# A decoder block on one Trainium2 core: the opening's table load, spare matmuls, and a new order of the first loads

## The chip, the cores and the metric

The kernel runs on one core of one Trainium2 chip. The core has a matrix engine (TensorE, in the profile PE, with its weight loads as PEld), VectorE (DVE), ScalarE (ACT), GpSimd (POOL), and SyncE (SP), which here issues all transfers (DMAs) between the chip's memory and the core's own. The engines run side by side and wait for one another on semaphores; each runs its own instructions strictly in the order in which they are written. The metric is the time of one execution on the device in microseconds (us).

## The reference: what is computed

One decoder layer over 256 tokens of width 2048, all in float32:

```
h = rmsnorm(x, g_pre_mix[l])
proj = h @ w_in[l]
nq, nkv, ngate, rq, rk, rv, rg, mq, bg = jnp.split(proj, pts, axis=-1)
y_a = nsa_attention(q_a, kv_a, gate_a, tbl, ...)
y_b = retention(q_r, k_r, v_r) * jax.nn.silu(rg)
mem_n = rmsnorm(mem, g_mem[l])
mkv = (mem_n @ w_mem_kv[l])
y_c = memory_attention(mq, mkv[:, :, 0], mkv[:, :, 1])
merged = bgate_0 * (y_a @ w_br_nsa[l]) + bgate_1 * (y_b @ w_br_ret[l]) + bgate_2 * (y_c @ w_br_mem[l])
x = x + rmsnorm(merged @ w_o[l], g_post_mix[l])
h2 = rmsnorm(x, g_pre_ffn[l])
...
```

The change touches only the first 75 us: the projection of x to the memory queries `mq`, the norm's factors, the gates' columns `ngate`, the first step of the bias table (`tbl`, made of `rel_bias`), and the first projection of `mem` to keys.

## The kernel before

**Tiles.** x is held by feature: 16 tiles of 128 features by 256 tokens. Weights come in chunks of 512 KB (128 partitions by 1024 numbers), four chunks to a quad; a quad is 256 output columns of one projection. To keep float32's precision on fast matmuls every operand is split in a high part and a low part, and each product is three matmuls: high by high, high by low, low by high. A quad is so 4 chunks of 24 matmuls with 256 columns each (L1361 to L1363, in `chunk_t`).

**How a chunk goes.** SP loads it into `wraw` (semaphore `loaded`), ScalarE copies it to `whi` (`hi`, L589), VectorE subtracts and writes `wlo` (`lo`, L861, semaphore `lo_done`), TensorE multiplies (`pe_done`). There are four buffers for chunks. SP loads a chunk of the next quad when VectorE has made the low part of the chunk that lay there; ScalarE writes `whi` again when TensorE is done with it. On ScalarE and VectorE `ahead(q)` means: the chunks of quad q + 1.

**The opening.** Quads 0 to 3 are the memory queries. Quads 4 to 7 (phase "mk") are the keys of `mem`, loaded by a loop on SP. During quads 0 and 1 ScalarE and VectorE also split x (L613, L892), square it (L606) and fold the squares (`fold`, L899, L903, L904). TensorE sums them over features (`token_sums`, L1526) after the second chunk of quad 1; VectorE and GpSimd make 1/rms (L909, L489, L913); TensorE spreads it to rows at the end of quad 1 (`rstd_to_rows`, L1533); VectorE copies these rows (`rows_out`, L919) and scales the finished banks with them (`by_column`, L871). The same is then done for `mem` during quads 2 and 3.

**The bias table.** TensorE makes one row per head from `rel_bias` (L1544, 384 columns); VectorE copies them out of the bank (L938, semaphore `s_rbc`); SP stores them, repeated, to a buffer in the chip's memory (L380, 1536 KB, semaphore `s_scr`), and reads them back with a shift for each partition into `tables` (L384, 1024 KB). The tables are first used by the sparse attention, far behind the opening.

**Order.** It is written out by hand for each engine. SP is one queue: what stands behind a wait on it is issued after that wait. In program order it holds: gains; four pieces of x and of quad 0, in turn; `eye`; quad 1; small constants and the gates' columns; quad 2; the four pieces of `mem`; two small loads; the wait for `s_rbc` and the store; quad 3; the wait for `s_scr` and the tables; then the loop for quads 4 and on.

Of the kernel before, what the change touches and what calls it, by code (L numbers as in the profile page):

```python
# [135 lines left out]
def build(nc, x, w_in, cmp_w1_k, cmp_w2_k, cmp_w1_v, cmp_w2_v, rel_bias,  # L136
# [3 lines left out]
    with ctx:  # L140
# [3 lines left out]
        def sem(name):  # L144
            return ctx.enter_context(nc.semaphore(name))
# [42 lines left out]
        s_pe2, s_oh, s_tab, s_tab2 = sem("w2_in"), sem("onehot_in"), sem("bias_tables_in"), sem("retention_tables_in")  # L188
        s_gpost = sem("post_gain_in")

        s_half, s_neg, s_pad, s_one = sem("half_const"), sem("masked_row"), sem("pads_zero"), sem("ones")


        s_ssq, s_sq, s_var, s_rstd = sem("squares"), sem("group_squares"), sem("mean_square"), sem("rstd")
# [120 lines left out]
        def rows(w, k0, col, n=GW, kt=CK):  # L315

            return w[0, k0 * P:(k0 + kt) * P, :].rearrange("(k p) n -> p k n", p=P)[:, :, bass.ds(col, n)]
# [3 lines left out]
        def _(sp):  # L321
            def quad(q, src, dst=lambda c: wraw[:, c]):

                for c in range(4):
                    if q:

                        sp.wait_ge(lo_done, 4 * (q - 1) + c + 1)
                    sp.dma_start(dst(c), src(c)).then_inc(loaded[c], 16)
# [33 lines left out]
            for c in range(4):  # L362
                sp.dma_start(arena[:, 1024 * c:1024 * (c + 1)], l_x[:, 1024 * c:1024 * (c + 1)]).then_inc(s_xt[c], 16)
                sp.dma_start(wraw[:, c], rows(w_in, 4 * c, C_MQ)).then_inc(loaded[c], 16)
            sp.dma_start(eye[:, :], c_eye[:, :]).then_inc(s_eye, 16)
            quad(1, lambda c: rows(w_in, 4 * c, C_MQ + GW))
            sp.dma_start(stack[:, :], c_stack[:, :]).then_inc(s_oh, 16)
            sp.dma_start(work[0:BUCKETS, W_RB:W_RB + P].rearrange("r (b h) -> r b h", b=COPIES),
                         rel_bias[:, :].unsqueeze(1).to_broadcast([BUCKETS, COPIES, HEADS])).then_inc(s_oh, 16)
            sp.dma_start(work[0:BUCKETS + 1, 1024:1024 + REL], c_onehot[:, :]).then_inc(s_oh, 16)  # L370
            sp.dma_start(wgr[:, :, :], rows(w_in, 0, C_NG, 24, KT)).then_inc(s_wg, 16)
            sp.dma_start(w2[:, 0], cmp_w2_k[0].rearrange("(k p) n -> p k n", p=P)).then_inc(s_pe2, 16)
            sp.dma_start(w2[:, 1], cmp_w2_v[0].rearrange("(k p) n -> p k n", p=P)).then_inc(s_pe2, 16)
            quad(2, lambda c: rows(w_in, 4 * c, C_MQ + 2 * GW))
            for c in range(4):
                sp.dma_start(arena[:, 4096 + 1024 * c:4096 + 1024 * (c + 1)], l_mem[:, 1024 * c:1024 * (c + 1)]).then_inc(s_mt_in[c], 16)
            sp.dma_start(conv[:, :, :].rearrange("p a n -> p (a n)"), l_conv[:, :]).then_inc(s_conv, 16)
            sp.dma_start(peT[:, :, :].rearrange("p a n -> p (a n)"), l_pe[:, :]).then_inc(s_pe2, 16)
            sp.wait_ge(s_rbc, 1)
            sp.dma_start(bass.AP(scratch.tensor, 0, [[REL, P], [P * REL, P // COPIES], [1, REL]]),  # L380
                         work[:, W_ROW:W_ROW + REL].unsqueeze(1).to_broadcast([P, P // COPIES, REL])).then_inc(s_scr, 16)
            quad(3, lambda c: rows(w_in, 4 * c, C_MQ + 3 * GW))
            sp.wait_ge(s_scr, 16)
            sp.dma_start(tables[:, :].rearrange("p (h n) -> p h n", h=HEADS),  # L384
                         bass.AP(scratch.tensor, P - 1, [[HEADS * REL - 1, P], [REL, HEADS], [1, S]])).then_inc(s_tab, 16)
# [88 lines left out]
        def _(pool):  # L474
            nc.gpsimd.memset(half, -0.5).then_inc(s_half, 1)
            pool.wait_ge(s_half, 1)
            nc.gpsimd.memset(ones, 1.0).then_inc(s_one, 1)
            pool.wait_ge(s_one, 1)
            nc.gpsimd.memset(work[BUCKETS:BUCKETS + 1, W_RB:W_RB + P], MASKED).then_inc(s_neg, 1)
            pool.wait_ge(s_neg, 1)  # L480

# [84 lines left out]
        def _(act):  # L566
# [41 lines left out]
            def tiles_hi(dst, n, c):  # L608

                act.wait_ge((s_xt, s_mt_in)[n][c], 16)  # L610
                for p in range(2):
                    for k in (4 * c + 2 * p, 4 * c + 2 * p + 1):
                        e = nc.scalar.activation(dst[:, k, :], by_feature(n)[:, k, :], ACT.Copy,  # L613
                                                 scale=gain[:, n * KT + k:n * KT + k + 1])
                    e.then_inc(s_trh, 1)

            act.wait_ge(s_gain, 16)
            for c in range(4):
                tiles_hi(h_hi, 0, c)
                hi(0, c)  # L620
            for c in range(4):
                square(0, c)
# [216 lines left out]
        def _(dve):  # L839
# [94 lines left out]
            V.tensor_scalar(st[:, 28:30], st[:, 38:40], 0.5, None, ALU.mult)  # L934
            rows_out(0)
            by_column(0, 0, arena[:, A_MQ:A_MQ + 512], 0, 1.0 / math.sqrt(MD), (), late=())
            dve.wait_ge(s_br, 1)
            V.tensor_copy(work[:, W_ROW:W_ROW + REL], ps[4][:, 0:REL]).then_inc(s_rbc, 1)  # L938
            by_column(1, 1, arena[:, A_MQ + 512:A_MQ + 1024], 0, 1.0 / math.sqrt(MD), (0, 1, 2))
            for c in range(4):  # L940
                tiles_lo(m_hi, m_lo, 1, c)
# [3 lines left out]
                    ahead(2, (2 * (c - 2), 2 * (c - 2) + 1))  # L945
            fold_rest()
            by_column(2, 0, arena[:, A_MQ + 1024:A_MQ + 1536], 0, 1.0 / math.sqrt(MD), (), 5, ())
            dve.wait_ge(s_gp, 1)
            V.tensor_tensor(work[0:48, W_SIG:W_SIG + S], ps[7][0:48, 0:S], rstd_rows(0)[0:48], ALU.mult).then_inc(s_gc, 1)
            mean_square(1)  # L950
# [399 lines left out]
        def _(pe):  # L1350
# [169 lines left out]

            def token_sums(n):

                pe.wait_ge(s_one, 1)
                pe.wait_ge(s_fold, n + 1)
                for t in range(TT):
                    e = T.matmul(ps[2 + n][:, t:t + 1], squared(0)[:, P * t:P * (t + 1)], ones[:, 0:1], start=True, stop=True)  # L1526
                e.then_inc(s_col, 1)
# [8 lines left out]

            for free in (m_o, a_s):
                pe.sem_inc(free, 1)
            quad(chunk_t, 0, 0, 0, H, tiles_ready=(s_trl, 0))
            quad(chunk_t, 1, 1, 0, H, {1: lambda: token_sums(0), 3: lambda: rstd_to_rows(0)})  # L1540

            pe.wait_ge(s_oh, 48)
            pe.wait_ge(s_neg, 1)
            T.matmul(ps[4][:, 0:REL], work[0:BUCKETS + 1, W_RB:W_RB + P],  # L1544
                     work[0:BUCKETS + 1, 1024:1024 + REL], start=True, stop=True).then_inc(s_br, 1)
            quad(chunk_t, 2, 5, 0, H)

            pe.wait_ge(s_wgl, 1)
            for k in range(KT):
# [341 lines left out]
```

## Time and profile before

| | us |
|---|---|
| median of 3 runs | 1728.15 (1727.6 to 1729.83) |
| profiled execution | 1727.3 |
| its span, first to last instruction | 1725.1 |
| TensorE busy | 1701.1 |
| VectorE, ScalarE, GpSimd busy | 1096.6, 818.3, 48.9 |

All times in the profile are in us from the span's start. A row of a timeline gives start, length, engine, line, operation, the tiles out<-in and their shapes; xN means that N such instructions in a row are merged. In brackets stands how long the engine was idle before it and what ended that. Matmuls are pipelined: the length of one includes its drain, so the distance of two starts, not the length, is what one costs. A row on a transfer gives its size and the time from its issue to its landing.

### The profile page before, as it was taken

How to read it: one execution, taken by the hardware profiler on the slowest of the kernel's cores; microseconds unless marked ns; L12 is line 12 of the kernel's file. 1: busy time of each engine (PE TensorE's matmuls, PEld its weight loads, DVE VectorE, ACT ScalarE, POOL GpSimd, SP SyncE). 2: the span in 40 equal slices, each digit the busy share in tenths (PEclk: the TensorE clock that was granted, in tenths of full speed). 3: DMA queues.
4: the chain of work that ended last, by engine and by line, in shares of the span. 5: the costliest groups of instructions: out<-in, count | busy, mean ns of one | idle time of the engine just before them, and what ended most of it. 6: DMA issues, size and time to landing. Idle time of an engine off the chain costs nothing.

```text
span 1725.1 us, 26360 instructions
## 1 busy us (share of the span) xinstructions
PE 1701.1 (99%) x9590; PEld 1493.8 (87%) x9590; DVE 1096.6 (64%) x1444; ACT 818.3 (47%) x1103; POOL 48.9 (3%) x51
## 2 busy tenths in 40 slices
PE   7999999999999999999999999999999999999997
PEld 6998999999888888888888888888888888888886
DVE  6645567666575554554565677676776676676777
ACT  7433345444434444444444565454454455454453
POOL 1000000000040000000000000000000000000000
PEclk9999999999999999999999999999999999999999
DMA  9756478444655666666557465656665665656654
GB/s 298 225 187 183 135 221 253 143 125 144 209 169 171 196 195 195 218 194 192 189 182 242 161 190 189 195 187 190 190 191 186 193 194 185 194 187 191 195 181 137
DMA packets 245992, 327.79 MB, mean 190 GB/s; under 512 B 12907, under 2 KB 167308, under 8 KB 245388
## 3 DMA queue, kind: packets, MB, share of 16 engines
q1 hardware_dynamic: 245900, 326.47, 61.0%
q8 instruction: 70, 1.15, 0.3%
q14 instruction: 22, 0.18, 0.0%
HBM read 321.71 MB, written 3.67 MB: 189 GB/s over the span
## 4 chain that ended last, share of the span: by engine, by line
PE 97%; DVE 1%; issue 1%; DMA 1%; ACT 0%; POOLq 0%; POOL 0%; DVEq 0%; SPq 0%; ACTq 0%
PE bank L1397 18%; PE bank L1387 15%; PE bank L1388 15%; PE bank L1389 15%; PE bank L1401 10%; PE bank L1361 5%; PE bank L1363 4%; PE bank L1362 4%; PE bank L1374 1%; PE bank L1376 1%; PE bank L1375 1%; PE bank L1642 0%; PE bank L1643 0%; PE bank L1680 0%; PE bank L1659 0%
## 5 line engine op out<-in xcount | busy, mean ns | idle before, releaser
L861 DVE TENSOR_TENSOR wlo<-wraw,whi 128x1024 fp32r<-128x1024 f32 x580 | 710.8, 1232 | 454.1 <-ACT whi L589 452.0
L589 ACT ACTIVATE whi<-wraw 128x1024 fp32r<-128x1024 f32 x580 | 612.6, 1059 | 689.7 <-PE bank L1389 386.5
L1397 PE MATMUL bank<-hx,whi 128*128 128x512 f32 x1376 | 344.5, 392 | 0.0
L1397 PEld LDWEIGHTS bank<-hx,whi 128*128 128x128 f32 x1376 | 248.0, 189 | 44.9
L1401 PEld LDWEIGHTS bank<-hx,wlo 128*128 128x128 f32 x1376 | 187.7, 190 | 13.4
L1401 PE MATMUL bank<-hx,wlo 128*128 128x256 f32 x1376 | 191.9, 282 | 0.0
L1387 PE MATMUL bank<-whi,hx 128*128 128x512 f32 x448 | 175.7, 392 | 0.0
L1389 PE MATMUL bank<-whi,hx 128*128 128x512 f32 x448 | 174.4, 389 | 0.0
L1388 PE MATMUL bank<-wlo,hx 128*128 128x512 f32 x448 | 174.3, 389 | 0.0
L1361 PE MATMUL bank<-hx,whi 128*128 128x256 f32 x512 | 147.8, 289 | 12.5 <-DVE wlo L861 12.5
L1387 PE MATMUL bank<-whi,r_hi 128*128 128x512 f32 x384 | 149.8, 390 | 0.0
L1388 PE MATMUL bank<-wlo,r_hi 128*128 128x512 f32 x384 | 149.5, 389 | 0.0
L1389 PE MATMUL bank<-whi,r_lo 128*128 128x512 f32 x384 | 149.4, 389 | 0.0
L1363 PE MATMUL bank<-hx,wlo 128*128 128x256 f32 x512 | 145.4, 284 | 0.0
L1362 PE MATMUL bank<-hx,whi 128*128 128x256 f32 x512 | 145.3, 284 | 0.0
L1387 PE MATMUL bank<-whi,m_hi 128*128 128x512 f32 x296 | 115.3, 389 | 0.0
L1389 PE MATMUL bank<-whi,m_lo 128*128 128x512 f32 x296 | 115.2, 389 | 0.0
L1388 PE MATMUL bank<-wlo,m_hi 128*128 128x512 f32 x296 | 115.2, 389 | 0.0
L1361 PEld LDWEIGHTS bank<-hx,whi 128*128 128x128 f32 x512 | 98.8, 193 | 13.6 <-issue 10.8
L1389 PEld LDWEIGHTS bank<-whi,hx 128*128 128x128 f32 x448 | 84.1, 188 | 17.6
L1387 PEld LDWEIGHTS bank<-whi,hx 128*128 128x128 f32 x448 | 84.1, 188 | 17.4
L1388 PEld LDWEIGHTS bank<-wlo,hx 128*128 128x128 f32 x448 | 84.1, 188 | 17.2
(258 smaller groups left out, 2135.2 us busy)
## 6 DMA issues: line engine op xcount, KB each, us to landing
wraw<-in_w_in SPq DMA_DIRECT2D x200, 512.0 KB, 3.7
wraw<-in_w_up SPq DMA_DIRECT2D x176, 512.0 KB, 4.3
wraw<-in_w_down SPq DMA_DIRECT2D x88, 512.0 KB, 4.2
wraw<-in_w_mem_kv SPq DMA_DIRECT2D x32, 512.0 KB, 3.7
wraw<-in_w_o SPq DMA_DIRECT2D x32, 512.0 KB, 4.4
wraw<-in_w_br_mem SPq DMA_DIRECT2D x16, 512.0 KB, 4.3
wraw<-in_w_br_nsa SPq DMA_DIRECT2D x16, 512.0 KB, 4.5
wraw<-in_w_br_ret SPq DMA_DIRECT2D x16, 512.0 KB, 4.3
```

The lines of the kernel that those rows point to most:

```text
L589: nc.scalar.activation(whi[:, c], wraw[:, c], ACT.Copy).then_inc(hi_done, 1)
L861: V.tensor_tensor(wlo[:, c], wraw[:, c], whi[:, c].bitcast(F32), ALU.subtract).then_inc(lo_done, 1)
L1361: T.matmul(o, wh, xh, start=first and k == 0 and t == 0, stop=False, skip_group_check=True)
L1362: T.matmul(o, wh, xl, start=False, stop=False, skip_group_check=True)
L1363: e = T.matmul(o, wl, xh, start=False, stop=last and k == CK - 1, skip_group_check=True)
L1374: T.matmul(o, xh, wh, start=first and k == 0 and t == 0, stop=False, skip_group_check=True)
L1375: T.matmul(o, xh, wl, start=False, stop=False, skip_group_check=True)
L1387: T.matmul(o, xh, vh[:, k, :], start=first and k == 0, stop=False)
L1388: T.matmul(o, xh, vl[:, k, :], start=False, stop=False)
L1389: e = T.matmul(o, xl, vh[:, k, :], start=False, stop=last and k == 1)
L1397: T.matmul(ps[UP_PAIRS[j][t]][:, :], whi[:, c, k, t * P:(t + 1) * P], hx[:, :, k0 + k, :], start=first and k == 0, stop=False, skip_group_ ...
L1401: e = T.matmul(ps[UP_PAIRS[j][t]][:, 0:S], wlo[:, c, k, t * P:(t + 1) * P], hx[:, 0, k0 + k, :], start=False, stop=last and k == CK - 1, s ...
```

## The change

Five edits, all in the opening:

1. ScalarE's first instruction is now a tiny activation on one column, which waits only for GpSimd's first constant. With it comes the load of the activation table.
2. GpSimd fills part of `whi[:, 3]` with ones; TensorE runs 20 matmuls of 512 columns on them into bank 3 before the first projection. Their result is not used. ScalarE's writing of that buffer (fourth chunk of quad 0) waits for their end.
3. On SP quad 2's loads stand behind quad 1's, with only `eye` and the gates' columns between; the other small loads and `mem` come after quad 2.
4. On SP quad 3's loads stand ahead of the wait for the bias rows and their store, not behind.
5. The bias rows' matmul on TensorE moves from before quad 2 to behind it, and VectorE's copy of them from before quad 2's low parts to behind the scaling of quad 2.

```
+            quad(1, lambda c: rows(w_in, 4 * c, C_MQ + GW))
             sp.dma_start(eye[:, :], c_eye[:, :]).then_inc(s_eye, 16)
-            quad(1, lambda c: rows(w_in, 4 * c, C_MQ + GW))
+            sp.dma_start(wgr[:, :, :], rows(w_in, 0, C_NG, 24, KT)).then_inc(s_wg, 16)
+            quad(2, lambda c: rows(w_in, 4 * c, C_MQ + 2 * GW))
...
             nc.gpsimd.memset(half, -0.5).then_inc(s_half, 1)
             pool.wait_ge(s_half, 1)
+            nc.gpsimd.memset(whi[:, 3].rearrange("p k n -> p (k n)")[:, 0:640].bitcast(F32), 1.0).then_inc(s_one, 1)
+            pool.wait_ge(s_one, 1)
             nc.gpsimd.memset(ones, 1.0).then_inc(s_one, 1)
...
+            act.wait_ge(s_half, 1)
+            nc.scalar.activation(st[:, 61:62], half, ACT.Copy)
             act.wait_ge(s_gain, 16)
             for c in range(4):
                 tiles_hi(h_hi, 0, c)
+                if c == 3:
+                    act.wait_ge(s_spare, 1)
                 hi(0, c)
...
+            pe.wait_ge(s_one, 1)
+            for n in range(SPARE):
+                flat_ones = whi[:, 3].rearrange("p k n -> p (k n)")
+                e = T.matmul(ps[3][:, :], flat_ones[:, 512:640], flat_ones[:, 0:512], start=True, stop=True)
+            e.then_inc(s_spare, 1)
             quad(chunk_t, 0, 0, 0, H, tiles_ready=(s_trl, 0))
...
+            quad(chunk_t, 2, 5, 0, H)
             pe.wait_ge(s_oh, 48)
             pe.wait_ge(s_neg, 1)
             T.matmul(ps[4][:, 0:REL], work[0:BUCKETS + 1, W_RB:W_RB + P],
                      work[0:BUCKETS + 1, 1024:1024 + REL], start=True, stop=True).then_inc(s_br, 1)
-            quad(chunk_t, 2, 5, 0, H)
```

On VectorE the wait for `s_br` and the copy with `s_rbc` move from behind `by_column(0, ...)` to behind `by_column(2, ...)`.

What stands in a row on SP's queue from the second constant on, before (`wraw<-in_w_in` is a quad, `bias_rows` the store, `tables` the tables, `in_w_mem_kv` the first chunk of quad 4):

```order
L372 DMA w<-in_cmp_w_k 128x2x128
L373 DMA w<-in_cmp_w_v 128x2x128
L328 DMA wraw<-in_w_in 128x4x256 [waits lo_done] x4
L376 DMA arena<-l_mem 128x1024 x4
L377 DMA conv<-l_conv 128x352
L378 DMA peT<-l_pe 128x64
L380 DMA bias_rows<-work 128x8x384 [waits bias_row_out]
L328 DMA wraw<-in_w_in 128x4x256 [waits lo_done] x4
L384 DMA tables<-bias_rows 128x8x256 [waits bias_stored]
```

And with the change:

```order
L329 DMA wraw<-in_w_in 128x4x256 [waits lo_done] x4
L370 DMA stack<-c_stack 64x56
L371 DMA work<-in_rel_bias 32x16x8
L373 DMA work<-c_onehot 33x384
L375 DMA arena<-l_mem 128x1024 x4
L376 DMA w<-in_cmp_w_k 128x2x128
L377 DMA w<-in_cmp_w_v 128x2x128
L378 DMA conv<-l_conv 128x352
L379 DMA peT<-l_pe 128x64
L329 DMA wraw<-in_w_in 128x4x256 [waits lo_done] x4
L382 DMA bias_rows<-work 128x8x384 [waits bias_row_out]
L385 DMA tables<-bias_rows 128x8x256 [waits bias_stored]
```

Quad 2 has moved ahead of the small loads and quad 3 ahead of the store; store, tables and the loop for quads 4 and on now follow one another with both waits between.

On VectorE, at the end of quad 1, the rows' copy, the scaling of bank 0, the bias rows and the low parts of quad 2, before:

```order
L919 COPY work<-bank 128x256 [waits rstd_rows]
L871 SCALAR_TENSOR_TENSOR arena<-bank,work 128x512 [waits pe_done,vector_chain]
L938 COPY work<-bank 128x384 [waits bias_rows]
L861 TENSOR_TENSOR wlo<-wraw,whi 128x1024 [waits hi_done] x3
L871 SCALAR_TENSOR_TENSOR arena<-bank,work 128x512 [waits pe_done]
```

With the change the copy stands 29 rows further on, behind the folds of mem's squares and the scaling of quad 2:

```order
L868 TENSOR_TENSOR wlo<-wraw,whi 128x1024 [waits hi_done,vector_chain]
L868 TENSOR_TENSOR wlo<-wraw,whi 128x1024 [waits hi_done]
L910 TENSOR_TENSOR arena<-arena 128x512
L911 TENSOR_TENSOR arena<-arena 128x256 [waits vector_chain]
L878 SCALAR_TENSOR_TENSOR arena<-bank,work 128x512 [waits pe_done]
L954 COPY work<-bank 128x384 [waits bias_rows]
L956 TENSOR_TENSOR work<-bank,work 48x256 [waits gate_product]
```

The copy (L938, now L954) left the place between the scaling of bank 0 and the low parts, and nothing else on VectorE changed places.

## Rows read from the trace of the kernel before

**Rows 1.** The page: engines (busy us, share, instructions); one group (busy us, mean ns).

```profile
PE 1701.1 (99%) x9590; PEld 1493.8 (87%) x9590; DVE 1096.6 (64%) x1444; ACT 818.3 (47%) x1103; POOL 48.9 (3%) x51
...
L589 ACT ACTIVATE whi<-wraw 128x1024 fp32r<-128x1024 f32 x580 | 612.6, 1059 | 689.7 <-PE bank L1389 386.5
```

**Rows 2.** Timeline of TensorE.

```profile
10.47 0.55 PE L1361 MATMUL bank<-hx,whi 128*128 128x256 f32 x1 [10.47 <-DVE wlo L861]
...
13.34 0.28 PE L1362 MATMUL bank<-hx,whi 128*128 128x256 f32 x1
...
29.05 0.50 PE L1526 MATMUL bank<-work,arena 128*128 128x1 f32 x4
...
35.78 0.91 PE L1544 MATMUL bank<-work 33*128 33x384 f32 x2
38.69 0.39 PE L1361 MATMUL bank<-hx,whi 128*128 128x256 f32 x1 [2.00 <-DVE wlo L861]
...
50.30 0.28 PE L1551 MATMUL bank<-hx,wg 128*128 128x256 f32 x1
...
66.86 0.36 PE L1361 MATMUL bank<-m_hi,whi 128*128 128x256 f32 x1
...
1716.36 0.39 PE L1808 MATMUL bank<-m_hi,r_lo 128*128 128x512 f32 x1
```

**Rows 3.** Timeline of ScalarE.

```profile
5.12 1.28 ACT L613 ACT_TABLE_LOAD   x1 [5.12 <-DMA arena<-l_x]
...
14.06 1.69 ACT L613 ACTIVATE hx<-arena,gain 128x256 fp32r<-128x256 f32 x4
```

**Rows 4.** Timeline of VectorE.

```profile
27.68 0.42 DVE L904 TENSOR_TENSOR arena<-arena 128x256 f32<-128x256 f32 x1
...
36.96 0.55 DVE L938 COPY work<-bank 128x384 f32<-128x384 f32 x1
37.42 3.49 DVE L861 TENSOR_TENSOR wlo<-wraw,whi 128x1024 fp32r<-128x1024 f32 x3
...
58.28 0.68 DVE L871 SCALAR_TENSOR_TENSOR arena<-bank,work 128x512 f32<-128x512 f32 x1
```

**Rows 5.** Stretches: length, busy PE, PEld, DVE, ACT, POOL, clock, DMA share, GB/s.

```profile
7.45:28.10 20.65, 17.62 (x137) 17.66 (x138) 20.36 (x30) 17.48 (x27) 0.00 (x0) 1.00 0.94 278
...
36.96:59.30 22.34, 20.61 (x172) 20.61 (x173) 22.19 (x34) 13.81 (x23) 0.00 (x0) 1.00 0.95 308
```

**Rows 6.** Timeline of SP's queue: start and length of the issue.

```profile
4.53 0.73 SPq L363 DMA_DIRECT2D arena<-l_x  x1
...
37.53 0.38 SPq L380 DMA_DIRECT2D bias_rows<-work  x1
...
42.67 0.37 SPq L328 DMA_DIRECT2D wraw<-in_w_in  x1
...
44.25 1.64 SPq L384 DMA_DIRECT2D tables<-bias_rows  x1
51.23 56.64 SPq L338 DMA_DIRECT2D wraw<-in_w_mem_kv  x21
```

**Rows 7.** Transfers issued at 4.5, 37.5, 42.7, 44.2, 51.2, 56: size, us to landing.

```profile
arena<-l_x SPq DMA_DIRECT2D x1, 512.0 KB, 9.2
...
bias_rows<-work SPq DMA_DIRECT2D x1, 1536.0 KB, 6.7
...
wraw<-in_w_in SPq DMA_DIRECT2D x1, 512.0 KB, 8.9
...
tables<-bias_rows SPq DMA_DIRECT2D x1, 1024.0 KB, 10.2
...
wraw<-in_w_mem_kv SPq DMA_DIRECT2D x1, 512.0 KB, 4.6
...
wraw<-in_w_mem_kv SPq DMA_DIRECT2D x1, 512.0 KB, 3.5
```

**Rows 8.** A stretch behind TensorE's last matmul, columns as in rows 5.

```profile
1720.00:1720.50 0.50, 0.00 (x0) 0.00 (x0) 0.50 (x2) 0.00 (x0) 0.00 (x0) 0.50 0.00 0
```

More of the change, by code:

```diff
@@ L46 @@
 STEPS = FF // 512
+SPARE = 20
 C_NQ = 0
@@ L189, in build @@
         s_gpost = sem("post_gain_in")
-        s_half, s_neg, s_pad, s_one = sem("half_const"), sem("masked_row"), sem("pads_zero"), sem("ones")
+        s_half, s_neg, s_pad, s_one, s_spare = sem("half_const"), sem("masked_row"), sem("pads_zero"), sem("ones"), sem("spare_done")
         s_ssq, s_sq, s_var, s_rstd = sem("squares"), sem("group_squares"), sem("mean_square"), sem("rstd")
@@ L370, in _ @@
             sp.dma_start(work[0:BUCKETS + 1, 1024:1024 + REL], c_onehot[:, :]).then_inc(s_oh, 16)
-            sp.dma_start(wgr[:, :, :], rows(w_in, 0, C_NG, 24, KT)).then_inc(s_wg, 16)
+            for c in range(4):
+                sp.dma_start(arena[:, 4096 + 1024 * c:4096 + 1024 * (c + 1)], l_mem[:, 1024 * c:1024 * (c + 1)]).then_inc(s_mt_in[c], 16)
             sp.dma_start(w2[:, 0], cmp_w2_k[0].rearrange("(k p) n -> p k n", p=P)).then_inc(s_pe2, 16)
             sp.dma_start(w2[:, 1], cmp_w2_v[0].rearrange("(k p) n -> p k n", p=P)).then_inc(s_pe2, 16)
-            quad(2, lambda c: rows(w_in, 4 * c, C_MQ + 2 * GW))
-            for c in range(4):
-                sp.dma_start(arena[:, 4096 + 1024 * c:4096 + 1024 * (c + 1)], l_mem[:, 1024 * c:1024 * (c + 1)]).then_inc(s_mt_in[c], 16)
             sp.dma_start(conv[:, :, :].rearrange("p a n -> p (a n)"), l_conv[:, :]).then_inc(s_conv, 16)
             sp.dma_start(peT[:, :, :].rearrange("p a n -> p (a n)"), l_pe[:, :]).then_inc(s_pe2, 16)
+            quad(3, lambda c: rows(w_in, 4 * c, C_MQ + 3 * GW))
             sp.wait_ge(s_rbc, 1)
@@ L381, in _ @@
                          work[:, W_ROW:W_ROW + REL].unsqueeze(1).to_broadcast([P, P // COPIES, REL])).then_inc(s_scr, 16)
-            quad(3, lambda c: rows(w_in, 4 * c, C_MQ + 3 * GW))
             sp.wait_ge(s_scr, 16)
@@ L476, in _ @@
             pool.wait_ge(s_half, 1)
+            nc.gpsimd.memset(whi[:, 3].rearrange("p k n -> p (k n)")[:, 0:640].bitcast(F32), 1.0).then_inc(s_one, 1)
+            pool.wait_ge(s_one, 1)
             nc.gpsimd.memset(ones, 1.0).then_inc(s_one, 1)
-            pool.wait_ge(s_one, 1)
+            pool.wait_ge(s_one, 2)
             nc.gpsimd.memset(work[BUCKETS:BUCKETS + 1, W_RB:W_RB + P], MASKED).then_inc(s_neg, 1)
@@ L936, in _ @@
             by_column(0, 0, arena[:, A_MQ:A_MQ + 512], 0, 1.0 / math.sqrt(MD), (), late=())
-            dve.wait_ge(s_br, 1)
-            V.tensor_copy(work[:, W_ROW:W_ROW + REL], ps[4][:, 0:REL]).then_inc(s_rbc, 1)
             by_column(1, 1, arena[:, A_MQ + 512:A_MQ + 1024], 0, 1.0 / math.sqrt(MD), (0, 1, 2))
@@ L947, in _ @@
             by_column(2, 0, arena[:, A_MQ + 1024:A_MQ + 1536], 0, 1.0 / math.sqrt(MD), (), 5, ())
+            dve.wait_ge(s_br, 1)
+            V.tensor_copy(work[:, W_ROW:W_ROW + REL], ps[4][:, 0:REL]).then_inc(s_rbc, 1)
             dve.wait_ge(s_gp, 1)
@@ L1521, in token_sums @@
             def token_sums(n):
-                pe.wait_ge(s_one, 1)
+                pe.wait_ge(s_one, 2)
                 pe.wait_ge(s_fold, n + 1)
```

## The prediction

> **What bounds the kernel now.** I read the busy shares first [rows 1]: TensorE is busy in 1701.1 of 1725.1 us, so only 24 us of the span can be won at all, and whatever leaves TensorE idle is added one for one. Then TensorE's own timeline for the first 70 us, where all edits lie [rows 2]. Three losses are to be seen there. The first matmul starts at 10.47. The matmuls up to 13.34 (13 of them) stand 0.21 us apart, against 0.12 later (96 from 38.69 to 50.30): a cold clock, 1.2 GHz where the rest has 2.4. And before 38.69 it idles 2.00 us for a low part of weights made by VectorE. Nothing idles between 38.69 and 66.86. Last I read what feeds it: ScalarE [rows 3], VectorE [rows 4, 5], SP's queue with the landings of its transfers [rows 6, 7].
>
> A quad takes four chunks; each chunk of weights is loaded, copied to its high part by ScalarE (1.06 us a chunk [rows 1]), subtracted to its low part by VectorE (three in 3.49 us, one alone 1.22 [rows 4]), and multiplied in 24 matmuls. Quads 0 to 3 are the memory queries, quad 4 is the first of the memory keys and starts at 66.86 [rows 2].
>
> **Step 1, the table load.** ScalarE loads its table at 5.12, only after the first piece of x is there, for 1.28 us [rows 3]. The tiny activation moves it to about 1 us, where ScalarE has nothing to do. So the first matmul comes up to 1.28 us earlier, near 9.2. But ScalarE soon runs into the transfers: the fourth piece of x lands at 4.53 + 9.2 = 13.73 [rows 6, 7], and ScalarE takes it at 14.06 [rows 3]. From then on it gains only some 0.3 us, and VectorE behind it as well.
>
> **Step 2, the spare matmuls.** 20 matmuls of 512 columns start when GpSimd has written the ones, its second memset, by my estimate near 1.6 us. At 0.21 us for 256 columns they are 0.43 us each cold: 20 are 8.5 us at worst (done at 10.1, 0.8 us too late), and if the clock rises as it did before, after 2.9 us, about 7 are cold and 13 warm at 0.24, done near 7.7. The idle 1.5 us before the real ones is less than the 2.00 us at 38.69, after which 96 matmuls ran at 0.12. So the first projection runs warm; taken alone this is 13 x (0.21 - 0.12) = 1.2 us. ScalarE's added wait for them stands before its fourth chunk, after 15, long after they end: nothing.
>
> **Step 3, where this gain goes.** Steps 1 and 2 together would bring TensorE 1.3 + 1.2 = 2.5 us forward. In the middle of quad 1 it needs the folded squares for the token sums (L1526 at 29.05). VectorE's last step on them ends at 27.68 + 0.42 = 28.10 [rows 4], at the end of a stretch from 7.45 in which it is busy for 20.36 of 20.65 us [rows 5], and is 0.3 us earlier now: 27.8. With the 0.14 us of a handover TensorE goes on at 27.95, that is 1.1 us earlier, not 2.5. The table load alone would have brought nearly all of it, so the spare matmuls are worth 0 to 0.2 us here. The skill says otherwise for a kernel taken by itself: the Trainium skill (TensorE: Matmul & The Clock Gate, HAM clock gate) has the first matmuls of an idle array at half rate, so that warming it ahead saves that ramp; by that alone the opening would give 2.5 us, and what VectorE's row allows is 1.1.
>
> **Step 4, third quad and bias rows.** The 2.00 us of idle time does not come from a late transfer. At the end of quad 1 TensorE makes the rstd rows (L1533, right before L1544 at 35.78), VectorE copies them, scales bank 0, copies the bias rows out (L938, 36.96 to 37.42), and then makes the first low part of quad 2, at 37.42 [rows 2, 4]. Loading quad 2 earlier changes none of these. Taking L938 out of that chain saves 0.46 us. But L1544 ran inside the idle time and is now behind quad 2, where TensorE has no idle time: 0.91 us, less 0.16 of drain that the next one overlaps, is 0.75 us added. Quad 2 starts 1.56 us earlier (37.13), quads 3 and 4 could start 1.56 - 0.75 = 0.81 us earlier, quad 4 at 66.05.
>
> The small rows (the gate columns, stack, rel_bias, onehot, w2, conv, peT) and mem move by a few us and cost nothing: what hides them is that ScalarE first uses mem when quad 1 has ended, near 36, and that quad 2, still ahead of it in SP's queue, goes out several us earlier now, as soon as quad 1's buffers are free. Were mem 1 us late, VectorE's stretch from 37.42 to 59.3 would be 1 us late.
>
> **Step 5, the decisive one: what stands behind the moved wait on SP's queue.** SP waits for the copied bias rows (37.53 before), stores them, waits for that store, issues the tables (44.25), and only then the loop that loads the memory keys, quads 4 on. That loop began at 51.23, set by quad 3's buffers [rows 6]. Now the copy L938 stands on VectorE behind the scaling of quad 2, which started at 58.28, in a stretch from 36.96 to 59.30 that VectorE fills (22.19 of 22.34 us) [rows 4, 5]. Moved by 1.56 that is 56.72; with 0.68 for the scaling and 0.55 for the copy, SP's wait ends at 57.9. Quad 4's weights, whose buffers came free at 51.23, wait behind it:
> the store: it took 6.7 us with some 2 us of other transfers ahead. Alone: a chunk of 512 KB takes 3.5 [rows 7], and one behind another lands 1.4 later (below); 1536 KB are 3.5 + 2 x 1.4 = 6.3. I take 6.2: 64.1.
> the tables: 1.64 us of issue, so the loop issues from 65.7. They landed at 44.25 + 10.2 = 54.45, 2.9 us after the last chunk ahead of them (quad 3's fourth, 42.7 + 8.9 = 51.6), and the chunk behind them 1.4 us later (51.23 + 4.6 = 55.8) [rows 6, 7]: transfers land in the order of issue. Alone they land at 64.1 + 3.5 + 1.4 = 69.0, and quad 4's first chunk 1.3 us later, 70.3. Bounds: 65.7 + 3.5 = 69.2 if nothing is ahead, 65.7 + 8.9 = 74.6 if the queue is as full as before [rows 7]. I take 70.3, since nothing else is in it.
> ScalarE 1.06, VectorE 1.22, handover 0.14: TensorE starts quad 4 at 72.7 instead of 66.86. It stands idle for 6.6 us, and the kernel is 5.85 us later. The following chunks land 1.4 us apart where TensorE takes 2.9 for one, so nothing more is lost.
> The Trainium skill (DMA: Bandwidth & Descriptors, Anatomy of one DMA) fits a transfer by 2.0 us plus its bytes at 436 GB/s; an estimate from that page for the store is 5.6 us instead of 6.2, which would make the sum 0.6 us smaller; this trace's chunk of 3.5 us, against 3.2 by the page, is nearer to mine.
>
> **Step 6, the clock again.** At the end of the program, with TensorE idle since its last matmul (1716.36 + 0.39 = 1716.75), the granted clock was down to 0.50, which is 1.2 GHz, at 1720.0, 3.25 us later [rows 2, 8]. An idle time of 6.6 us is well over that, so quad 4 starts cold, as the opening did: 1.2 us (0 to 1.6).
>
> **Sum.** +5.85 + 1.2 = +7.05 us. Against the profiled execution: span 1725.1 becomes 1732.2, its time 1727.3 becomes 1734.4. The median of the three runs (1728.15) is 0.85 above that execution, so I put the median at 1735.2, 0.4% slower. After quad 4 TensorE is the engine that all wait for, so nothing gives the time back.
>
> **Rivals.** First: quad 4's weights arrive in time after all. TensorE wants them at 66.05, so they must land by 66.05 - 2.4 = 63.6, that is 6.7 us before my time. This would need the copy L938 to come at about 51, before VectorE's work on mem. For it: TensorE has the bias rows ready by about 49.6. Against it: VectorE runs in its written order, and the copy stands behind all that work. It gives -0.81: 1727.3, no change. 6%.
> Second, on the other side: that, and the third quad's early load also ends the 2.00 us idle time, with the opening's 2.5 us kept. -2.5 - 2.0 + 0.75 = -3.75: 1724.4, faster. It decides at two points: the squares must be folded by 26.5 rather than 27.8, and the low part of quad 2 must be free of the rstd rows; the rows of VectorE speak against both. 4%.
> Third: the stall is there but shorter, because store and tables overlap better or the clock stays up: 5 us of delay of quad 4 less 1 and no cold restart, 1731 to 1733. 5%.
> Fourth: transfers as slow as with a full queue: 74.6 for the first chunk instead of 70.3, 1739.5. 7%.
>
> **How the numbers follow.** The forecast, between 1733 and 1738 by the bounds of store (4.7, which is 6.7 less what was ahead, to 6.7), first chunk (69.2 and up), clock (0 to 1.6) and opening (0 to 2.5), has 78%. The range 1732 to 1738.5 holds it and most of the third rival. A measurement tells about 0.2%, 3.5 us. Slower by more: 0.89 (forecast, the fourth and most of the third); within: 0.07; faster: 0.04.
>
> **What the profile will show.** ScalarE's table load near 1 us; first matmul near 9.2 and 0.12 apart at once; L1526 near 28, with 1 us or more of wait for VectorE before it; quad 2 at about 37.1, still behind an idle time of 2 us or more; the store issued near 57.9, the tables near 64.1; ScalarE waiting for the first chunk of the memory keys until about 70; TensorE idle for 6 to 7 us before quad 4 near 72.7, and then 10 or more matmuls 0.21 apart. I am wrong if SP issues the memory keys' first chunk before about 60, or if quad 4 starts by 67.

## The result and the profile after

The changed kernel takes 1735.86 us (median of 6 runs, 1735.21 to 1737.0), the kernel before 1727.78 (6 runs, 1727.08 to 1729.83). The ratio is 1.0042, 95% interval 1.0031 to 1.0052: slower by 0.4%, as forecast (1735.2, within 1732 to 1738.5). The profiled execution of the changed kernel took 1735.92 us with a span of 1733.7, that is 8.6 us over the span before.

The page of the changed kernel, engines (busy us, share, instructions); [rows 1] is its counterpart:

```profile
PE 1709.0 (99%) x9610; PEld 1499.5 (86%) x9610; DVE 1097.3 (63%) x1444; ACT 819.1 (47%) x1104; POOL 49.6 (3%) x52
```

This line alone says little: TensorE is busy 7.9 us longer, and 6.85 us of that are spare matmuls, which lie in time that was idle before. The timeline of TensorE in the changed kernel says where the time is, against [rows 2] (L1368 is now the first matmul of a product, L1533 the token sums, L1540 the rstd rows, L1557 the bias rows):

```profile
1.58 6.85 PE L1549 MATMUL bank<-whi 128*128 128x512 f32 x20 [1.58 <-POOL whi L478]
9.68 0.35 PE L1368 MATMUL bank<-hx,whi 128*128 128x256 f32 x1 [1.25 <-DVE wlo L868]
9.87 0.28 PE L1369 MATMUL bank<-hx,whi 128*128 128x256 f32 x1
...
28.24 0.58 PE L1533 MATMUL bank<-work,arena 128*128 128x1 f32 x4 [1.00 <-DVE arena L911]
...
34.52 0.61 PE L1540 MATMUL bank<-work 128*128 128x128 f32 x4
37.50 0.38 PE L1368 MATMUL bank<-hx,whi 128*128 128x256 f32 x1 [2.37 <-DVE wlo L868]
...
49.21 0.91 PE L1557 MATMUL bank<-work 33*128 33x384 f32 x2
50.05 0.38 PE L1563 MATMUL bank<-hx,wg 128*128 128x256 f32 x1
...
73.86 0.55 PE L1368 MATMUL bank<-m_hi,whi 128*128 128x256 f32 x1 [7.03 <-DVE wlo L868]
74.22 0.41 PE L1369 MATMUL bank<-m_lo,whi 128*128 128x256 f32 x1
...
78.83 0.36 PE L1368 MATMUL bank<-m_hi,whi 128*128 128x256 f32 x1
```

The opening is better: the projection starts 0.79 us earlier and warm. Before the token sums TensorE waits 1.00 us for VectorE, so there the gain is 0.81. The idle time ahead of quad 2 is still there, 2.37 us. Then comes the price: 7.03 us of idle time ahead of quad 4, which starts at 73.86 instead of 66.86, and whose first chunk takes 4.97 us to the next one's start, where the warm chunk of the kernel before, with the rstd rows behind it as here, took 3.32 (next start at 70.18). The whole loss stands in these two numbers: 7.00 + 1.65 = 8.65 us, against 8.6 in the span.

What led to it is seen on SP's queue in the changed kernel, against [rows 6], and in the landings of the store, the tables and quad 4's first chunk (issued at 58.3, 63.9, 64.65), against [rows 7]:

```profile
58.27 0.37 SPq L382 DMA_DIRECT2D bias_rows<-work  x1
63.92 0.36 SPq L385 DMA_DIRECT2D tables<-bias_rows  x1
64.65 54.74 SPq L339 DMA_DIRECT2D wraw<-in_w_mem_kv  x22
```

```profile
bias_rows<-work SPq DMA_DIRECT2D x1, 1536.0 KB, 5.6
...
tables<-bias_rows SPq DMA_DIRECT2D x1, 1024.0 KB, 6.0
...
wraw<-in_w_mem_kv SPq DMA_DIRECT2D x1, 512.0 KB, 6.7
```

The loop that loads the memory keys begins at 64.65, not at 51.23. Its first chunk lands at 71.35 and passes through ScalarE and VectorE one behind the other (timelines of both in the changed kernel):

```profile
71.40 1.06 ACT L592 ACTIVATE whi<-wraw 128x1024 fp32r<-128x1024 f32 x1 [10.71 <-DMA wraw<-in_w_mem_kv]
...
72.49 1.23 DVE L868 TENSOR_TENSOR wlo<-wraw,whi 128x1024 fp32r<-128x1024 f32 x1 [7.04 <-ACT whi L592]
```

The stretches of the changed kernel around it, columns as in [rows 5], show the clock, the third number from the end, against [rows 8]: it falls between 70.5 and 71 and rises only within 76 to 78.

```profile
70.00:70.50 0.50, 0.00 (x0) 0.00 (x0) 0.00 (x0) 0.00 (x0) 0.00 (x0) 1.00 1.11 356
70.50:71.00 0.50, 0.00 (x0) 0.00 (x0) 0.00 (x0) 0.00 (x0) 0.00 (x0) 0.78 1.09 348
71.00:72.00 1.00, 0.00 (x0) 0.00 (x0) 0.00 (x0) 0.60 (x1) 0.00 (x0) 0.50 1.11 349
...
76.00:78.00 2.00, 2.00 (x13) 2.00 (x13) 2.00 (x3) 0.81 (x1) 0.50 (x1) 0.60 0.79 213
```

### The profile page after: what moved, and what is told of

The parts are those of the page before. It is cut to its first block, busy times and chain, and to the rows that moved or that the text cites. A ratio compares the mean times of both kernels' runs of the same rounds, so it can differ in the third digit from the quotient of the medians.

```text
span 1733.7 us, 26403 instructions
## 1 busy us (share of the span) xinstructions
PE 1709.0 (99%) x9610; PEld 1499.5 (86%) x9610; DVE 1097.3 (63%) x1444; ACT 819.1 (47%) x1104; POOL 49.6 (3%) x52
## 4 chain that ended last, share of the span: by engine, by line
PE 93%; DVE 3%; DMA 2%; issue 1%; ACT 1%; SPq 0%; POOLq 0%; POOL 0%; DVEq 0%; ACTq 0%
PE bank L1404 18%; PE bank L1394 15%; PE bank L1396 15%; PE bank L1395 15%; PE bank L1408 9%; PE bank L1368 4%; PE bank L1369 3%; PE bank L1370 3%; PE bank L1381 1%; PE bank L1383 1%; PE bank L1382 1%; DVE wlo L868 1%; DMA arena<-l_x 1%; DVE arena L906 0%; PE bank L1692 0%
## 5 line engine op out<-in xcount | busy, mean ns | idle before, releaser
L1368 PE MATMUL bank<-hx,whi 128*128 128x256 f32 x512 | 147.3, 288 | 3.6 <-DVE wlo L868 3.6
L1368 PEld LDWEIGHTS bank<-hx,whi 128*128 128x128 f32 x512 | 98.1, 192 | 4.8 <-DVE wlo L868 2.6
```

The costliest lines, as they stand in the source:

```text
L1368: T.matmul(o, wh, xh, start=first and k == 0 and t == 0, stop=False, skip_group_check=True)
```

## The experiments

The theory: the loss is quad 4's loads, which stand behind two waits on SP's queue, plus a cold clock. The chief rival: the stall belongs to the later copy on VectorE or to the traffic of store and tables, wherever the loads stand. Ratios are against the kernel before, run on the same chip in the same sitting. Medians of different kernels that are set side by side below come in part from different sittings; in these the median of the kernel before lay between 1727.78 and 1729.27, for a reason that is given below.

**The loads of quad 4 ahead of both waits** (peeled):

```
             quad(3, lambda c: rows(w_in, 4 * c, C_MQ + 3 * GW))
+            quad(Q0["mk"] + 0, lambda c: rows(w_mem_kv, 4 * c, 0 * GW))
             sp.wait_ge(s_rbc, 1)
...
-            loop(Q0["mk"], 2, 2, cols(w_mem_kv[:, :, :], 0))
+            quad(Q0["mk"] + 1, lambda c: rows(w_mem_kv, 4 * c, 1 * GW))
+            loop(Q0["mk"] + 2, 1, 2, cols(w_mem_kv[:, :, :], 2 * GW))
```

> The changed kernel with quad 4's loads issued on SP ahead of the wait for the bias rows and quad 5's behind the store and tables; nothing else differs. Theory (the loads of quad 4 stood behind two waits on SP's queue): they are issued from about 50 us, quad 4 starts at 66.6 to 66.9 without a stall and without a cold clock; the time falls by about 8.5 us to 1727.3 (before: 1727.8). Rival (the stall comes from the later copy on VectorE or from the traffic of store and tables, wherever the loads stand): quad 4 starts after 70 and the time stays above 1733.

Measured: 1727.89 us (10 runs, 1726.23 to 1728.99), ratio 0.9991 (0.9981 to 1.0001). The loads are issued at 49.79, the stall is gone and with it the 8 us of the changed kernel (ratio 0.9991 instead of 1.0042), though the copy, the store and the tables are where the change put them. The rival falls. Quad 4 started at 67.99, not at 66.6 to 66.9. The cause is in its timeline of TensorE and in its stretches:

```profile
37.41 0.58 PE L1370 MATMUL bank<-hx,whi 128*128 128x256 f32 x1 [2.38 <-DVE wlo L870]
37.79 0.41 PE L1371 MATMUL bank<-hx,whi 128*128 128x256 f32 x1
38.01 0.41 PE L1372 MATMUL bank<-hx,wlo 128*128 128x256 f32 x1
...
67.99 0.36 PE L1370 MATMUL bank<-m_hi,whi 128*128 128x256 f32 x1
```

```profile
36.50:37.00 0.50, 0.00 (x0) 0.00 (x0) 0.50 (x1) 0.50 (x3) 0.00 (x0) 1.00 1.03 410
37.00:37.50 0.50, 0.09 (x1) 0.09 (x1) 0.50 (x2) 0.50 (x2) 0.00 (x0) 0.61 0.99 358
37.50:38.00 0.50, 0.50 (x2) 0.50 (x3) 0.50 (x1) 0.50 (x1) 0.00 (x0) 0.50 1.04 330
...
41.00:50.00 9.00, 9.00 (x77) 9.00 (x76) 8.93 (x17) 7.89 (x13) 0.00 (x0) 1.00 0.53 169
```

Here the granted clock fell in the 2.38 us ahead of quad 2, and quad 2 began with matmuls 0.21 us apart. From quad 2's start to quad 4's are 30.58 us, against 29.23 in a kernel whose clock stayed up there (gap_filled, below), so the fall cost 1.35. In the changed kernel's profile the same stretch, with 2.37 us of idle time, had kept 1.00:

```profile
37.00:37.50 0.50, 0.00 (x0) 0.00 (x0) 0.50 (x2) 0.50 (x3) 0.00 (x0) 1.00 1.02 362
```

**The loads of quad 4 between the store and the wait for it** (q4_mid), the same edit with `quad(Q0["mk"] + 0, ...)` one wait further down:

```
             sp.dma_start(bass.AP(scratch.tensor, 0, ...), ...).then_inc(s_scr, 16)
+            quad(Q0["mk"] + 0, lambda c: rows(w_mem_kv, 4 * c, 0 * GW))
             sp.wait_ge(s_scr, 16)
```

> The changed kernel with quad 4's loads issued between the store of the bias rows and the wait for it. Theory: only the first of the two waits (for VectorE's copy, 58.3) is left ahead of them; the first chunk lands behind the store's 1536 KB at about 65.3, TensorE starts quad 4 at about 67.8, an idle time of 1 us, warm. Time about 1728.8. Rival (the first wait costs nearly all of the stall, the store and the tables little): quad 4 starts after 71, time 1733 or more.

Measured: 1729.58 us (1728.88 to 1731.5), ratio 1.0003 (0.9994 to 1.0013). Loads issued from 58.75, first chunk landed at 66.65, quad 4 started at 69.12:

```profile
69.12 0.35 PE L1370 MATMUL bank<-m_hi,whi 128*128 128x256 f32 x1 [0.85 <-DVE wlo L870]
```

The clock had fallen ahead of quad 2 in this profile too, so TensorE was ready for quad 4 only at 68.27, not at 66.83 as in the changed kernel. That hid part of the stall: VectorE's copy came as early as in the changed kernel (57.76 here, 57.69 there), and with it the store and the landing. So it is the start to compare, not the idle time. The first wait and the store's traffic put quad 4 at 69.12, 2.3 us after TensorE would be ready with a warm quad 2; the second wait and the tables put it at 73.86, the other 4.7. That the idle time is near the expected 1 us is luck: the chunk landed 1.3 us later than expected, behind the store, and TensorE was 1.4 us late. The medians bear this out: q4_mid is 1.69 us above peeled in the same sitting, between the 1.1 by which quad 4 starts later where both clocks fell (69.12 against 67.99) and the 2.3. The rival (nearly all of it from the first wait) falls.

**VectorE's copy earlier, SP's order as in the change** (early_copy):

```
                 if c >= 2:
                     ahead(2, (2 * (c - 2), 2 * (c - 2) + 1))
+                if c == 2:
+                    dve.wait_ge(s_br, 1)
+                    V.tensor_copy(work[:, W_ROW:W_ROW + REL], ps[4][:, 0:REL]).then_inc(s_rbc, 1)
             fold_rest()
             by_column(2, 0, arena[:, A_MQ + 1024:A_MQ + 1536], 0, 1.0 / math.sqrt(MD), (), 5, ())
-            dve.wait_ge(s_br, 1)
-            V.tensor_copy(work[:, W_ROW:W_ROW + REL], ps[4][:, 0:REL]).then_inc(s_rbc, 1)
```

> The changed kernel with VectorE's copy of the bias rows some 7 us earlier, behind the first two low parts of quad 3 instead of behind the scaling of quad 2; SP's order is that of the change. Theory (the stall is the sum of a late copy and of store and tables ahead of quad 4's loads): the copy ends near 51.5, the store is issued near 51.5, the tables near 57.2, quad 4's first load near 58, lands near 64.6, and TensorE starts quad 4 at about 67.1, with an idle time under 0.8 us and a warm clock; time about 1728.3 (up to 1.3 more where the clock falls ahead of quad 2). Rival (the loads have to wait for something else too, such as the queue's traffic): quad 4 starts after 69.

Measured: 1728.07 us (1727.45 to 1729.31), ratio 0.9996 (0.9987 to 1.0006). Store at 51.12, tables at 57.63, the loop at 58.36; quad 4 started at 67.00, after 0.54 us of idle time. It bears out the chain from the other end: 7.15 us earlier on SP's queue, by VectorE's earlier copy, is 6.5 us less of stall. Either of two small moves, the loads' or the copy's, takes the stall away, all but 0.54 us.

**TensorE kept at work through the stall** (clock_held):

```
+            pe.wait_ge(s_rbc, 1)
+            for n in range(24):
+                T.matmul(ps[4][:, :], h_hi[:, 0, 0:P], h_hi[:, 0:2, :], start=True, stop=True)
             pe.wait_ge(s_trl, KT)
             for n in range(4):
```

> The changed kernel with 24 matmuls of 512 columns on x's high parts into an idle bank, put between quad 3 and quad 4, so that TensorE works for 5.8 us of the 7.0 us stall. Theory: quad 4 starts at 73.9 as before but with its matmuls 0.12 us apart from the first; 1.65 us less than the changed kernel, 1734.2. Rival (the slow matmuls after the stall cost nothing, since weights arrive no faster): no difference, 1735.9.

Measured: 1734.1 us (8 runs, 1733.67 to 1734.92), ratio 1.0031 (1.0020 to 1.0042). Its timeline of TensorE:

```profile
66.38 5.63 PE L1577 MATMUL bank<-hx 128*128 128x512 f32 x24
...
74.14 0.36 PE L1368 MATMUL bank<-m_hi,whi 128*128 128x256 f32 x1 [2.12 <-DVE wlo L868]
...
77.45 0.36 PE L1368 MATMUL bank<-m_hi,whi 128*128 128x256 f32 x1
```

The first chunk of quad 4 takes 3.31 us here and 4.97 in the changed kernel: the cold start costs 1.66 us. The medians, of two sittings, differ by 1.76; the spans of the two profiles differ by 1.0 only (1733.7 and 1732.7), of which 0.28 is the later start of quad 4 here, and the profiled execution is one of the two slowest of the eight. Quad 4 starts no earlier than in the changed kernel, as expected; the rival, a slow start that costs nothing, falls.

**The table load alone** (table_only), on the kernel before:

```
+            act.wait_ge(s_half, 1)
+            nc.scalar.activation(st[:, 61:62], half, ACT.Copy)
             act.wait_ge(s_gain, 16)
```

> The kernel before with the early activation (the table load) alone, no spare matmuls, no reordering. Theory (VectorE's folded squares bound the middle of quad 1): the first matmul comes near 9.7, cold, and the token sums start near 28.3, as with the spare matmuls (28.24); time about 0.75 us below before, 1727.0. Rival (the warm clock is what brought the token sums forward): the token sums start at 29.0 or at most 0.3 earlier, time as before.

Measured: 1728.39 us (1726.61 to 1729.41), ratio 0.9994 (0.9984 to 1.0004): not to be told from before by the time. In the profile the first matmul is at 9.50 and the token sums at 28.67, without a wait for VectorE, whose folds ended at 27.96. That is 0.38 us earlier than before and 0.43 later than in the changed kernel. Neither side had it: the theory said 28.3, the rival 28.7 at the earliest. VectorE's squares do not bound the token sums here, as TensorE, cold from 9.50 to 13.69, arrives after them: the warm clock has a share in the gain.

**The change without the spare matmuls** (peeled_no_spare), on peeled: the ones, the 20 matmuls, `s_spare` and the wait for it are taken out.

> The kernel peeled without the spare matmuls, their ones and the wait for them. Theory (VectorE's squares take the gain of the warm clock): first matmul near 9.5 at 0.21 us apart for 3 to 4 us, token sums at 28.2 to 28.7 with no wait for VectorE or a short one, against 28.15 in peeled; time 0 to 0.5 us above peeled at the same clock in quad 2. Rival (the spare matmuls are worth the whole ramp): token sums 1.2 us later than in peeled, 29.3.

Measured: 1728.7 us (1726.77 to 1730.13), ratio 0.9997 (0.9988 to 1.0007). First matmul at 9.40 and cold to 13.38, token sums at 28.48 without a wait; with the spare matmuls 28.15, after a wait of 1.10. So TensorE is ready 1.43 us earlier with them (27.05), and the token sums come 0.33 us earlier: VectorE's squares, which ended at 28.00 in peeled, take the rest. The 0.33 is of one pair of profiles; in the nine kept profiles with spare matmuls the token sums start between 27.88 and 28.31, all behind a wait of 1.00 to 1.10. The medians, of two sittings, are 0.8 us apart.

**TensorE kept at work ahead of quad 2** (gap_filled), on peeled:

```
+            for n in range(9):
+                T.matmul(ps[4][:, :], h_hi[:, 0, 0:P], h_hi[:, 0:2, :], start=True, stop=True)
             quad(chunk_t, 2, 5, 0, H)
```

> The kernel peeled (quad 4's loads ahead of the bias rows' wait) with 9 matmuls of 512 columns on x's high parts put into TensorE's idle 2.4 us ahead of quad 2. In the profile of peeled the granted clock was 0.50 from about 37.3 to 40.5 there, in that of the changed kernel it stayed 1.00. Theory (TensorE's idle time ahead of quad 2 lets the clock fall in some executions): quad 2 starts at 37.4 as in peeled, always at 0.12 us apart, quad 4 at 66.6; this profile 1.3 us shorter than that of peeled (span 1724.3), and the executions lie closer together than peeled's 1726.2 to 1729.0, at 1726.2 to 1727. Rival (the fall of the clock in peeled is chance and not bound to the gap): same spread as peeled.

Measured: 1726.92 us, ratio 0.9992 (0.9983 to 1.0002), span 1724.7. Quad 2 started at 37.24 and warm, quad 4 at 66.47. The ten runs lie within 1.1 us (1726.57 to 1727.71) where peeled's ten, in another sitting, spread over 2.8. The rival (the same spread) falls: with the gap filled the clock's fall no longer shows in the times.

**The low parts of quad 2 ahead of the wait for the rstd rows**, on the kernel before (lows_only) and on peeled (lows_first):

```
+            ahead(1, (0, 1))
             rows_out(0)
...
-            by_column(1, 1, arena[:, A_MQ + 512:A_MQ + 1024], 0, 1.0 / math.sqrt(MD), (0, 1, 2))
+            by_column(1, 1, arena[:, A_MQ + 512:A_MQ + 1024], 0, 1.0 / math.sqrt(MD), (2,))
```

> The kernel before with one edit that is not in the change: VectorE makes the first two low parts of quad 2 before it waits for the rstd rows, in the 4.7 us in which it is idle there. Theory (the 2.00 us of idle time of TensorE ahead of quad 2 come from VectorE's order alone, not from the loads): quad 2 starts right behind the bias matmul at 36.7, 2.0 us earlier; time 2.0 us below before or, where before loses its clock in that gap, up to 3.3 below. Rival (quad 2's weights come too late for it, since they land at 29.4 and later): quad 2 starts after 38, time as before.

Measured: 1726.26 us (1724.83 to 1727.07), ratio 0.9982 (0.9972 to 0.9992). In its profile the idle time ahead of quad 2 is gone: rstd rows at 36.74, bias rows at 37.28, quad 2 at 38.12, that is 1.38 us behind the rstd rows' start instead of 3.45. The expected 36.7 was missed because the opening of this execution ran cold until 16.61, far longer than in the others, and its token sums came at 30.54, 1.49 us later than before. It is one of the two slowest of the ten.

> The kernel peeled (all edits of the change, quad 4's loads ahead of the bias rows' wait) with the same edit on VectorE: two low parts of quad 2 ahead of the wait for the rstd rows. Theory: no idle time ahead of quad 2, which starts at 35.0 and warm; quad 4 starts at 64.3 to 64.6; span about 1722.0, time about 1724.2. Rival (VectorE's stretch behind it becomes the bound, with the gates or quad 3 waiting for it): quad 2 starts at 35.0 but quad 4 not before 66, time 1726 or more.

Measured: 1724.15 us (9 runs, 1723.88 to 1725.06), ratio 0.9976 (0.9966 to 0.9987): faster than both kernels; its slowest run is below the fastest of the 30 of the kernel before beside it (1726.89). The timeline of VectorE shows where the two low parts went, into idle time, and that of TensorE has no idle time ahead of quad 2 and quad 4:

```profile
30.01 2.35 DVE L870 TENSOR_TENSOR wlo<-wraw,whi 128x1024 fp32r<-128x1024 f32 x2
34.81 0.42 DVE L928 COPY work<-bank 128x256 f32<-128x256 f32 x1 [2.44 <-PE bank L1543]
```

```profile
34.16 0.61 PE L1543 MATMUL bank<-work 128*128 128x128 f32 x4
34.52 0.36 PE L1371 MATMUL bank<-hx,whi 128*128 128x256 f32 x1
...
46.21 0.91 PE L1560 MATMUL bank<-work 33*128 33x384 f32 x2
47.05 0.38 PE L1566 MATMUL bank<-hx,wg 128*128 128x256 f32 x1
...
63.73 0.36 PE L1371 MATMUL bank<-m_hi,whi 128*128 128x256 f32 x1
```

Its runs lie within 1.2 us. The rival of a bound by VectorE falls: quad 4 starts at 63.73, even 0.6 us earlier than expected.

**The same with quad 2 loaded as late as before** (late_load): on lows_first, the four loads of quad 2 go back behind the loads of stack, rel_bias, onehot and w2.

> The kernel lows_first (1724.2) with quad 2's loads on SP behind the small constants, as before the change. Theory (loading quad 2 earlier is worth nothing, with VectorE's order mended too, since its chunks land by 30 and VectorE makes the low parts between 30.3 and 35): same time as lows_first within 0.4 us, quad 2 at 34.5 to 34.8. Rival (the earlier load is what lets VectorE fill its idle time): quad 2 starts later than 35.5, time 1725 or more.

Measured: 1724.59 us (1723.75 to 1724.76), ratio 0.9977 (0.9967 to 0.9986); quad 2 at 34.63. The median is 0.44 us above that of lows_first, just outside the 0.4 expected, but from another sitting; the ratios agree within 0.0001, and quad 4 starts at 63.83 instead of 63.73. The earlier load is worth nothing that can be measured, even where VectorE could use it.

**The bias rows' matmul back in the idle time ahead of quad 2** (bias_in_gap), on peeled:

```
+            pe.wait_ge(s_oh, 48)
+            pe.wait_ge(s_neg, 1)
+            T.matmul(ps[4][:, 0:REL], ...).then_inc(s_br, 1)
             quad(chunk_t, 2, 5, 0, H)
-            pe.wait_ge(s_oh, 48)
-            pe.wait_ge(s_neg, 1)
-            T.matmul(ps[4][:, 0:REL], ...).then_inc(s_br, 1)
```

> The kernel peeled with the bias rows' matmul back ahead of quad 2, in TensorE's idle time of 2.4 us; VectorE's copy stays where the change has it. Theory: quad 2 starts as in peeled (37.4), with an idle time of 1.5 us, which keeps the clock up; the gates' matmuls follow quad 2 at once, so that quads 3 and 4 start 0.84 us earlier than in gap_filled (59.57 and 66.47 there for the gates by token and quad 4): 65.6 for quad 4; time about 1726.0. Rival (the moved matmul costs nothing, as VectorE or the gates bound the stretch anyway): quad 4 at 66.4, time as gap_filled, 1726.9.

Measured: 1726.71 us (1725.41 to 1727.89), ratio 0.9989 (0.9980 to 0.9999). In the profile:

```profile
37.43 0.39 PE L1370 MATMUL bank<-hx,whi 128*128 128x256 f32 x1 [1.53 <-DVE wlo L870]
...
65.59 0.36 PE L1370 MATMUL bank<-m_hi,whi 128*128 128x256 f32 x1
```

From quad 2's start to quad 4's are 28.16 us, against 29.23 in gap_filled, 1.07 less, and 28.17 in the kernel before. The expected 0.84 is only the distance 49.21 to 50.05 in the changed kernel; the matmuls on both sides of it stand 0.21 and 0.22 us from their neighbours instead of 0.12, which makes 1.03. So the rival of a free move falls by the profile.

The time does not decide it. The profiled execution is the fastest of the ten; they spread over 2.5 us, and their median is nearer to the rival's 1726.9 than to the theory's 1726.0. The mean granted clock, which is on record for every run, is 0.999 in the five fastest and 0.998 in the five slowest. The likely reading is that the clock falls in some executions in an idle time of 1.53 us too, but that is not shown: the profile has one in which it stayed at 1.00, and a slow one was not profiled.

## Why the prediction was right, and where its steps were off

**Step 5, the moved wait, was right in mechanism and place**; peeled, q4_mid and early_copy show it from three sides. The terms, forecast first, then as the changed kernel's profile has them: end of SP's wait 57.9, 58.3; the store 6.2, 5.65; tables landed 69.0, 69.9; first chunk landed 70.3, 71.35; start of quad 4 72.7, 73.86. The store was faster than in the row before (6.7), where others were ahead of it. The estimate of 5.6 us that the prediction worked out from the Trainium skill (DMA: Bandwidth & Descriptors, Anatomy of one DMA) met it, though the page gives its fit for transfers issued from GpSimd, and this one was issued from SP. Mis-sized was the stretch from the store's landing to that of the first chunk, tables and chunk together: I priced it at 6.2 us, and it took 7.4 (63.92 to 71.35), and 8.0 in clock_held, where SP's order is the same. I priced the 1024 KB of the tables as two plain chunks behind each other, 4.9 us, and they took 6.0. But in clock_held they took 5.4 and the first chunk landed 7.3 us after its issue instead of 6.7: the two were under way at the same time, and what each costs by itself is not shown. The issue of 1.64 us that I took from the row before was 0.36 here, with the queue empty, which changed nothing, as the landing decides.

**Step 6, the clock, was right and too small**: 1.65 us instead of 1.2, just above its upper bound of 1.6. It was priced by the 13 cold matmuls of the opening, and here the first 16 were cold (0.21 us apart up to 77.42). The clock_held run shows it alone.

**Steps 1 to 3, the opening, were right in mechanism and short in size.** TensorE did wait for VectorE's squares, 1.00 us. But the token sums came 0.81 us earlier, not 1.1, since ScalarE gained nothing: the fourth piece of x was issued at 4.87 and landed 9.1 later, at 13.97. I had assumed its landing of before, 13.73. ScalarE began its squares at 16.59, where the kernel before had 16.61, and VectorE's last fold ended at 28.08 instead of 28.10. The kernel before was bound by TensorE itself there, which came 0.95 us after the folds; that is what could be gained. Two statements of step 3 do not hold: the table load alone brings 0.38 of the 0.81 us (table_only), not nearly all, and the spare matmuls are worth 0.33 us by the pair peeled and peeled_no_spare, not 0 to 0.2.

**Step 4 was right that the early load of quad 2 changes nothing** and that the 2.00 us come from VectorE's order (late_load, lows_only). The bias rows' matmul costs 1.07 us behind quad 2 (bias_in_gap against gap_filled), not 0.75.

**One premise of step 2 does not hold in general.** I took from one profile that an idle time of 2.00 us leaves the clock up. The profile of peeled shows it falling in 2.38 us, and those of q4_mid and peeled_no_spare in 2.37. This did not enter the sum, since the changed kernel's profile kept its clock there, but it decides what the repaired kernel is worth. It also bears on the kernel before: its 30 runs beside lows_first lie in two groups, 14 from 1726.89 to 1728.47 and 16 from 1729.13 to 1730.93. The mean granted clock on record is 0.999 in 13 of the 14 (0.998 in the other) and 0.997 or 0.998 in the 16. That mean also holds the fall behind TensorE's last matmul, which costs no time, so a single value says little; but two groups that part so cleanly point to less clock in the upper one. That it lost it ahead of quad 2 fits gap_filled, lows_first and late_load, whose runs lie close together, but no execution of the upper group was profiled, so the place is not shown. Nor does it explain all: the groups' medians are 2.4 us apart, and the fall ahead of quad 2 cost 1.35 in peeled. A rival for the rest was not tested: the length of the opening's cold stretch, which cost 1.49 us in the profile of lows_only. The ten runs of lows_only spread over 2.2 us, with no idle time ahead of quad 2 in its profile.

The sum: forecast +7.05 us, +8.08 by the medians, +8.6 by the two profiled spans. The 1.6 us between forecast and spans are 0.4 from the opening up to the end of SP's wait, -0.5 from the store, 1.2 from tables and first chunk, 0.1 from there to quad 4 and 0.45 from the clock. That the median came within 0.7 us of the forecast is luck in part: for the profiled execution I had said 1734.4, and it took 1735.92; the 0.85 us that I added because the median before lay above its profile did not recur (1735.86 against 1735.92). The loss also depends on the group in which the kernel before runs. In the result's sitting five of its six runs were of the lower one; against the upper group's median, 1729.95, the changed kernel is 5.9 us slower. A fall of the clock ahead of quad 2 costs the kernel before its time, while in the changed kernel quad 4 waits for SP's queue anyway.

## What to carry to other kernels

A load that stands behind a wait on an in-order queue inherits the due time of that wait; before a wait is moved later, list what is issued behind it and by when each is wanted. Ask of every idle time what the waited-for engine was doing: here VectorE itself stood idle for 4.7 us with work at hand, and a swap of its order (lows_first against peeled, 3.7 us by the medians) gave more than the earlier loads, warm-up and table load together (peeled against before, 1.4). Work placed in idle time is free only until it is moved out of it. When a stall is measured in one execution, compare the time at which the data is there, not the idle time: the idle time also shrinks when the waiting engine is late itself.

## What the runs showed of the hardware that was not expected

The clock's fall after a short idle time is not sure either way. Six kept profiles have an idle time of 2.37 or 2.38 us ahead of quad 2: the granted clock stayed at 1.00 in those of the changed kernel, clock_held and early_copy and fell to 0.50 in those of peeled, q4_mid and peeled_no_spare, where it was back within 40 to 41. Nor is its rise: the cold matmuls of the opening lasted from 10.47 to 13.34 in the profile of before, from 9.50 to 13.69 in that of table_only and from 10.49 to 16.61 in that of lows_only (timeline of TensorE of lows_only):

```profile
16.39 0.41 PE L1362 MATMUL bank<-hx,whi 128*128 128x256 f32 x1
16.61 0.31 PE L1363 MATMUL bank<-hx,whi 128*128 128x256 f32 x1
16.76 0.28 PE L1364 MATMUL bank<-hx,wlo 128*128 128x256 f32 x1
```

The granted clock of the profile does not show the opening's cold stretch (it says 1.00 there); the distance of the matmuls does.

The tables' read, 1024 KB in rows of 1 KB that begin at shifted places, took 5.3 us in peeled and 5.4 in peeled_no_spare, where the next load was issued 2.6 us or more behind it. That is some 0.4 us more than the 4.9 that the prediction worked out for two plain chunks, an estimate. With other loads issued 0.4 to 1.1 us behind it, it took 5.4 to 6.6 (5.4 in clock_held and early_copy, 6.0 in the changed kernel, 6.6 in gap_filled and bias_in_gap); what decides within that range is not shown.
